# Three key pieces split before the second head's gates, two more landing buffers, and the value pieces' low parts made before the copy of w0

**Profile.** One profiled execution on the slowest core, in us unless ns is written; L12 is line 12 of the kernel. 1 busy time (PEld: TensorE's weight loads), 2 busy tenths in 40 slices (PEclk: granted clock), 3 DMA queues, 4 the chain that ended last, 5 costly groups with the idle time before them and its releaser, 6 DMA issues.

```text
span 459.1 us, 6483 instructions; the slowest of 8 cores (444.6 to 459.1 us)
## 1 busy us (share of the span) xinstructions
PE 409.7 (89%) x2238; PEld 357.7 (78%) x2238; DVE 245.5 (53%) x259; ACT 229.0 (50%) x353; POOL 145.4 (32%) x64
## 2 busy tenths in 40 slices
PE   0799979999899999999999999998697999859783
PEld 0776858888778988998988898988686988647573
DVE  2575494836643530455556282421212287998895
ACT  2888636054264523568656243231123398915475
POOL 4675370210442221332101011010112268864560
PEclk9999895699999889999999999999898988979998
DMA  8983420110796890005217576442253869939801
GB/s 184 324 225 86 99 46 2 45 30 17 170 269 206 275 264 11 1 1 156 83 39 212 159 232 167 160 137 38 101 169 152 286 194 335 327 140 271 293 35 46
DMA packets 37779, 68.69 MB, mean 150 GB/s; under 512 B 4274, under 2 KB 17074, under 8 KB 37748
## 3 DMA queue, kind: packets, MB, share of 16 engines
q1 hardware_dynamic: 37460, 68.03, 49.9%
q10 hardware_dynamic: 288, 0.26, 0.3%
HBM read 67.76 MB, written 0.52 MB: 149 GB/s over the span
## 4 chain that ended last, share of the span: by engine, by line
PE 68%; DVE 8%; issue 8%; ACT 7%; DMA 7%; POOL 1%; SPq 1%; ACTq 0%; DVEq 0%; POOLq 0%
PE psT L951 9%; PE psC L686 8%; PE psT L962 7%; PE psA L921 6%; PE psB L811 5%; PE psB L921 4%; PE psA L811 4%; DVE LOW L592 3%; PE psA L983 3%; ACT HIGH L1072 3%; PE psC L883 3%; DMA xin<-in_x 3%; DMA hnf<-in_x 3%; PE psB L972 2%; PE psA L709 2%
## 5 line engine op out<-in xcount | busy, mean ns | idle before, releaser
L592 POOL TENSOR_TENSOR LOW<-RAW,HIGH 128x1024 fp32r<-128x1024 f32 x40 | 110.8, 2780 | 161.3 <-ACT HIGH L1072 161.2
L1072 ACT ACTIVATE HIGH<-RAW 128x1024 fp32r<-128x1024 f32 x82 | 83.0, 1054 | 22.7 <-DMA RAW<-in_w_in 12.2
L592 DVE TENSOR_TENSOR LOW<-RAW,HIGH 128x1024 fp32r<-128x1024 f32 x42 | 81.6, 1962 | 15.6 <-ACT HIGH L1072 15.5
L649 POOL TENSOR_TENSOR hnf<-hnf,small 128x1024 f32<-128x1024 f32 x8 | 15.2, 1898 | 127.4 <-DMA hnf<-in_x 127.4
L951 PE MATMUL psT<-WT,hnh 128*128 128x512 f32 (+1 forms) x192 | 50.0, 347 | 0.0
L951 PEld LDWEIGHTS psT<-WT,hnh 128*128 128x128 f32 x192 | 34.0, 188 | 4.5
L1441 DVE TENSOR_TENSOR ahl<-psT,ahh 128x512 fp32r<-128x512 f32 x8 | 5.5, 692 | 54.2 <-ACT ahh L1072 54.2
L951 PE MATMUL psT<-WT,hnl 128*128 128x512 f32 (+1 forms) x96 | 33.3, 347 | 0.0
L1628 DVE TENSOR_TENSOR_SCAN T<-T,T 128x1024 f32<-128x1024 f32 (+7 forms) x8 | 11.1, 1392 | 36.6 <-ACT T L1301 36.6
L686 PE MATMUL psC<-HIGH,hTo 128*128 128x512 f32 x96 | 30.3, 417 | 0.0
L921 PE MATMUL psA<-HT,QP 128*128 128x512 f32 (+1 forms) x144 | 29.7, 361 | 0.0
(11 more groups left out here) (237 smaller groups left out, 927.7 us busy)
## 6 DMA issues: line engine op xcount, KB each, us to landing
RAW<-in_w_in SPq DMA_DIRECT2D x64, 512.0 KB, 6.2
xin<-in_x SPq DMA_DIRECT2D x8, 512.0 KB, 11.8
RAW<-in_wk_t SPq DMA_DIRECT2D x8, 512.0 KB, 4.6
hnf<-in_x SPq DMA_DIRECT2D x8, 512.0 KB, 6.1
RAW<-in_w_out_sb SPq DMA_DIRECT2D x8, 512.0 KB, 5.6
RAW<-in_w_out_gla SPq DMA_DIRECT2D x8, 512.0 KB, 6.8
RAW<-in_w_out SPq DMA_DIRECT2D x8, 512.0 KB, 5.7
RAW<-in_w_ple_gate SPq DMA_DIRECT2D x8, 512.0 KB, 6.1
```

Source lines behind the costliest of these rows:

```text
L592: ins_of(LOW[raw_slot[n]][:, :], raw(n)[:, :], HIGH[high_slot[n]][:, :].bitcast(F32), ALU.subtract).then_inc(w_low[on_pool(n)], 1)
L649: g.tensor_tensor(hnf[k % 2][:, :, :], hnf[k % 2][:, :, :], rs, ALU.mult).then_inc(hn_scaled, 1)
L1072: return s.activation(out_, in_, ACT.Copy, scale=scale)
```

**Timings so far.**

| | core 0 (slowest) |
|---|---|
| profiled execution, device time | 460.76 us |
| its span, first to last instruction | 459.1 us |
| spans of the eight cores | 444.6 to 459.1 us |
| TensorE matmul / weight load busy | 409.7 us (89%) / 357.7 us (78%) |
| VectorE / ScalarE / GpSimd busy | 245.5 / 229.0 / 145.4 us |
| DMA | 68.69 MB, mean 150 GB/s |

**Modification.**

1. ScalarE makes HIGH of `ka` 2 and `ka` 3 right behind `decays(0)` and ahead of `gate_logs(1)`; before, `ka` 2 came behind `gate_logs(1)` and `ka` 3, with `qb` 0, behind the copy of `qaT`. HIGH of `qb` 0 comes behind `decays(1)`, no longer ahead of it.
2. `qb` 3 and `qb` 4 land in two RAW buffers of their own that are used once, free from the end of head 0's keys. The small tiles e0s, to_end, step and span move to make room. In the rotation `qb` 6 and 7 now land where `ka` 2 and 3 were, `ga` 0, 1 and 2 where `qb` 0, 1 and 2 were; from `wkt` 0 on each piece follows the same piece as before.
3. In VectorE's value loop LOW of `wva` k-1 stands ahead of the copy of w0, no longer behind `low_slice`.

```diff
-    MORE_RAWS = [(piece_of["qb", 5], None), (piece_of["gb", 6], ("w", 2, 0)), (piece_of["mb", 2], ("ah", KD - 2)),
+    MORE_RAWS = [(piece_of["qb", 3], ("k", 0)), (piece_of["qb", 4], ("k", 0)), (piece_of["qb", 5], None), (piece_of["gb", 6], ("w", 2, 0)), (piece_of["mb", 2], ("ah", KD - 2)),
...
-    def take_slots(which, few, more):
+    def take_slots(which, few, more, once):
...
-            if name_of[n][0] != "ple":
+            if name_of[n] not in once:
                 last[s] = n
...
-    raw_slot, raw_turn, raw_before = take_slots(list(range(len(pieces))), RAWS, MORE_RAWS)
-    high_slot, _, high_before = take_slots(split_pieces, HIGHS, MORE_HIGHS)
+    raw_slot, raw_turn, raw_before = take_slots(list(range(len(pieces))), RAWS, MORE_RAWS,
+                                                (("qb", 3), ("qb", 4), ("ple", 0), ("ple", 1)))
+    high_slot, _, high_before = take_slots(split_pieces, HIGHS, MORE_HIGHS, (("ple", 0), ("ple", 1)))
...
-        R3 + 3.125, R1 + 16, R3 + 7.125, R3 + 11.125, R0 + 40, R0 + 44, R2 + 4]
+        R1 + 24, R1 + 52, R3 + 3.125, R1 + 16, R3 + 7.125, R3 + 11.125, R0 + 40, R0 + 44, R2 + 4]
...
             decays(0)
+            high_parts("ka", 3)
             gate_logs(1)
-            high_parts("ka", 2)
             is_full(act, "qaT")
             frees(copy(qaT[:, :], at("qaT")[:, :]), "qaT")
+            decays(1)
             high_parts("qb", 0)
-            decays(1)
             gate_logs(2)
...
                 for name, _, i in gates_of(k, 0):
                     low_pieces(name, i)
+                if k:
+                    low_pieces("wva", k - 1)
                 is_full(dve, ("w0", k))
...
                 if k + 1 < KD:
                     low_slice(k + 1)
-                if k:
-                    low_pieces("wva", k - 1)
```

More of the change, by code:

```diff
@@ L236, in hybrid_block @@
     SPANS = (NB - 1) * (NB - 1)
-    e0s, to_end, step_, span_ = [[place(f"{n}{i}", [P, w_], R1 + 28 * i + 24 + o_) for i in range(2)] for n, w_, o_ in (
-        ("e0s", NB, 0), ("to_end", CPB * NB, 0.125), ("step", SPANS, 0.25), ("span", SPANS, 0.5))]
+    e0s, to_end, step_, span_ = [[place(f"{n}{i}", [P, w_], R4 + 36 + 0.53125 * i + o_) for i in range(2)]
+                                 for n, w_, o_ in (("e0s", NB, 0), ("to_end", CPB * NB, 0.03125),
+                                                   ("step", SPANS, 0.09375), ("span", SPANS, 0.3125))]
     LR_A, LR_B, LR_C = 0, 2 * RANK, 4 * RANK
```

**After the run.** Run time went down by 4.0%.

The kernel after took 439.99 us (median of 4 runs, 437.98 to 441.33) beside 458.59 us for the kernel before (median of 4 runs, 456.99 to 486.68). The ratio is 0.9597, with a 95% interval of 0.9529 to 0.9666: 4% faster, 18.6 us. The forecast was 441 us. A run counts as slow when one die takes over 1% longer at a lower granted clock, or when it lies over 1.5% above the fastest of its kernel; the ratios, and the differences between kernels of one chip, leave such runs out, while the medians in us hold them. The profiled execution took 439.53 us; its slowest core is 5, with a span of 436.8 us (before: 459.1).

The account below looks back on a forecast made before the run. TensorE's waits and slow-clock stretches were taken as the bound. Core 0's 459.1 - 10.8 + 6.3 - 12.3 gave 442.3, 444.0 with what lies around the span, less 2.6 for the median 441.4, said as 441 us; range 433 to 450.

Parts of the forecast that it names:

- The bound: TensorE's waits and slow running: 2.88 us for Qs of head 0, 1.2 GHz behind it, 9.0 us for LOW of wva.
- Part 1: Key phase, core 0: the 2.88 us wait for Qs and the slow stretch (7.9) go; -10.8 us, between -2.9 and -10.8.
- The ScalarE price: Before gate_logs(1): HIGH of ka 2 and 3 cost ScalarE 1.99 us together and fit its idle gap of 1.96 us.
- qb 0 behind qb 1: After head 1's keys, GpSimd makes qb 0 and qb 1 back to back; two pieces leave a 0.2 us stall, counted as 0.
- Part 2: Query phase, core 0: stall from 1.60 to about 2.9 us (+1.3), slow clock +5.0; +6.3 us, between -1.6 and +9.
- Part 3: Value phase, slices 4 to 6: waits for LOW of wva and slow stretches go; -12.3 us on core 0, between -5.2 and -12.3.
- The sum: Core 0's span: 459.1 - 10.8 + 6.3 - 12.3 = 442.3 us.
- stand by the median: Whole kernel: 2.6 us taken off, as the profiled execution stood that far above the median of the runs; 444.0 to 441.4.
- A better query phase: Rival, chance 0.20: head 3 isn't held up, the 1.60 us stall goes and no slow stretch comes; 433.5 us.
- The slow clock: Rival, chance 0.15: the key phase's stall goes, but a slow stretch comes there or in later phases; 7.9 back, 449 us.
- the last two: Rivals: ka 3 lands late and the stall stays (0.07, 452 us); GpSimd pieces hit heads 1 and 3, slower (0.05, 462 us).

Follow-up runs that it names:

- Part 1 alone: Kernel before with only HIGH of ka 2 and 3 ahead of gate_logs(1) and HIGH of qb 0 behind decays(1): 448.95 us, ratio 0.9742.
- (b): Kernel before with only HIGH of qb 0 moved behind decays(1), HIGH of ka 2 and 3 left in place: 454.16 us, two runs 9 us apart.
- before again: The kernel before, unchanged, profiled a second time: 454.79 us.
- part 2 alone: Kernel before with only the two buffers of their own for qb 3 and 4, no change of an order: 462.17 us, ratio 1.0073.
- part 3 alone: Kernel before with only LOW of wva k-1 moved ahead of the copy of w0: 444.17 us, ratio 0.9692.

**Why the prediction was right, and where its steps missed.**

- **The bound.** It was right that TensorE's waits and its slow stretches are what counts, and that the wait for Qs and the slow stretch behind it go together. Part 1 alone shows it.
- **Part 1** was forecast as -10.8 us on core 0; its key phase lost 12.2. The wait (2.9) and the slow stretch (7.9, about half of 17 us at 0.50) are gone as forecast. The rest fits the 0.81, at which this core ran for 12 us of the key phase in the profile before, and not after. The ScalarE price held too: it was read off the HIGH parts of ka 3 and qb 0 (1.99), and those of ka 2 and ka 3 took 2.00.
- **One product was left out.** The prediction took qd and qi as held up. So was ke, which stands ahead of them: 2.53 us in the profile before, core 0, against 1.21 after.
```profile
59.99 2.53 DVE L1554 TENSOR_TENSOR ke<-enb,to_end 128x1024 f32<-128x1024 f32 x1
```
- **qb 0 behind qb 1** did not come about as I put it: GpSimd makes them at 71.0 and 75.2, not back to back. The price I gave for two pieces, 0.2 us, was wrong as well: (b) has 1.4. I took 2.7 off 2.88. But the wait with three pieces is 3.5 us on the cores without a stretch at 0.81 in front of it, and the third piece adds 2.2 to VectorE, as qi shows (2.44 against 0.28). The 2.7 was too long: a piece takes 2.4 alone (2.39 at 71.00), and the 8.11 for three hold a second one of 3.4, which began while ke still ran. Nothing hung on this price.
- **Part 2** was forecast as a loss: 1.3 us more of wait and 5.0 of slow clock. The way it comes about was right, GpSimd's passes beside head 3 on all cores. The wait became 3.1 us (forecast 2.9). The slow clock was mis-sized: core 0 has none and core 5 has 17 us, which costs 8.5; in the query phase core 0 changed by +0.4 and core 5 by +9.7. As the slowest core sets the time, what I should have priced is the longest of eight draws, not core 2's stretch.
- **Part 3** was forecast as -12.3 on core 0, and its value phase lost 15.8; on core 5, where 5.2 were forecast, 5.8. The three waits and the longer ones are gone. The difference on core 0 fits the 0.81, for 24 us in that phase.
- **The sum** came to 442.3 for core 0. Core 0 has 430.6, so the sum is 11.7 too high for the core it was made for: 5.9 in the query phase, where no slow stretch came, 1.4 in the key phase, 3.5 in the value phase, 1.0 and 3.0 in the other two, less 3.1 by which core 0 came later to its first key matmul. The profile before had 78 us at 0.81 on core 0, worth up to 15 us, which I counted as the kernel's own and left in.
- **The total is in part luck.** The slowest core is now core 5, 6.2 us behind core 0, with the slow stretch that core 0 lacks. And the forecast took 2.6 us off to stand by the median, as the profile before lay above it; the profile after lies 0.5 below its own. These make up for most of what the terms missed, and leave 441 against 439.99.
- **The rivals.** A better query phase (0.20) did not come with this change; it is nearly what the change would have brought without its part 2. The slow clock came back behind the new wait, but not in the key phase. ka 3 had landed in time, and head 1 has no wait, so the last two did not come either.

What stays open: alone, part 2 costs 0.7%, on top of parts 1 and 3 it costs about 2%. I take it that before, other late cores hide part of it, as the slowest core is set by several phases; no run here tells that apart. Nor is it shown what decides whether 3.1 us of waiting is followed by no slow stretch or by one of 20 us.

**What to carry to other kernels.**

Where GpSimd and VectorE both work from SBUF, look at which small VectorE products stand beside a GpSimd pass: here a product of 0.28 us took as long as the pass. When three such passes can't be moved, put the result that TensorE asks for next among them, and not behind the operations that they block; here that was worth 9.3 us. More buffers are no gain in themselves: landing two pieces earlier put the passes side by side on every core, and cost more than the late loads did, which kept them apart on most.

**What the runs showed of the hardware.**

- Short waits of TensorE differ in what they cost behind them. After the 3.5 us wait of the key phase the clock stood at 1.2 GHz for 7 to 20 us on all 24 cores of three profiles (before again, part 2 alone, part 3 alone). After 3.0 to 3.2 us in the query phase it did so in 27 of 32 cases, for 3 to 24 us (14 of 16 in the two profiles of the kernel after, 6 of 8 in that of part 2 alone).
- Shorter ones: after 2.0 to 2.7 us in the query phase it did so in 5 of 12 cases, after 1.7 us on none of 8 cores (LOW of qb 4 on VectorE), after 1.3 to 1.4 us in the key phase on 2 of 8, and after a pair of 0.9 us waits on none of 16. The longest of those 5 is on core 2 of part 1 alone:
```profile
PE psB L709 <- DVE LOW L592: 2.3, 1, 2.3
...
120.80:137.70 16.90, 16.90 (x62) 0.50 0.33 101
```
- The same kernel had stretches at 0.81 on all eight cores in one profiled execution and on none in another, with spans of the slowest core of 459.1 and 452.3 us.
